# Attention edges cut by GpSimd on the exponentials instead of penalty products on TensorE

## What was changed

The score tiles at an edge get no second product. GpSimd sets the exponentials outside the mask to zero in place (`cut`, an `affine_select` over the key tile concerned). Key tiles are taken from the diagonal back to the farthest, in both branches. The values of a step with an edge tile are multiplied one step later than those of the others, and the exponentials have four buffers instead of three. The table of penalties and its load are gone. The layout in HBM and the rest of the kernel stay.

```diff
@@ def scores(l, i):
-                    mi = 0 if kt == qt else 1 if (br == 2 and kt == qt - 4) else None
-                    ins = e.matmul(PS(b), lhsT=Kall[:, key_set(br, g), kt * 128:(kt + 1) * 128], rhs=queries_of(qt, g),
-                                   start=True, stop=(mi is None))
-                    if mi is not None:
-                        ins = e.matmul(PS(b), lhsT=identb[:], rhs=mneg[:, mi, :], start=False, stop=True)
-                    ins.then_inc(*done("pe_done", ("filled",) + unit))
+                    e.matmul(PS(b), lhsT=Kall[:, key_set(br, g), kt * 128:(kt + 1) * 128], rhs=queries_of(qt, g),
+                             start=True, stop=True).then_inc(*done("pe_done", ("filled",) + unit))
@@ def values(l, i):
-                first = kts[0] == (max(0, qt - 4) if br == 2 else 0)
-                last = kts[-1] == qt
+                first = kts[0] == qt
+                last = kts[-1] == (max(0, qt - 4) if br == 2 else 0)
...
-                on.wait_ge(*point("p", l, i))
+                on.wait_ge(*point("cut" if edge_tile(i) is not None else "p", l, i))
@@ TensorE, def attend(l):
                     if i + 2 < len(STEPS):
                         scores(l, i + 2)
-                    values(l, i)
+                    if i and edge_tile(i - 1) is not None:
+                        values(l, i - 1)
+                    if edge_tile(i) is None:
+                        values(l, i)
@@ ScalarE, def exps(i):
-                    if i >= 3:
-                        on.wait_ge(*point("pv", l, i - 3))
+                    if i >= 4:
+                        on.wait_ge(*point("pv", l, i - 4))
@@ GpSimd, def attend(l):
+                def cut(i):
+                    r, _, _, _, kts = STEPS[i]
+                    j = edge_tile(i)
+                    tile = exp_buf(i)[:, j * 512:(j + 1) * 512].rearrange("p (h t) -> p h t", h=4)
+                    on.wait_ge(*point("p", l, i))
+                    if kts[j] == r // 2:
+                        e.affine_select(out=tile, in_=tile, pattern=[[0, 4], [1, 128]], compare_op=ALU.is_ge, fill=0.0,
+                                        base=0, channel_multiplier=-1).then_inc(*done("pool_done", ("cut", l, i)))
+                    else:
+                        e.affine_select(out=tile, in_=tile, pattern=[[0, 4], [-1, 128]], compare_op=ALU.is_ge, fill=0.0,
+                                        base=-1, channel_multiplier=1).then_inc(*done("pool_done", ("cut", l, i)))
...
                 for i, (r, j, n, br, kts) in enumerate(STEPS):
+                    if edge_tile(i) is not None:
+                        cut(i)
                     if i in CS_AT:
                         edge(CS_AT[i])
@@ buffers and steps
         def exp_buf(i):
-            return av((72 + i % 3 * 2) * KB, 2 * KB, BF16)
+            return av((72 + i % 4 * 2) * KB, 2 * KB, BF16)
@@ def row_steps():
-                for br, kts in ((2, list(range(max(0, qt - 4), qt + 1))), (1, list(range(qt + 1)))):
+                for br, kts in ((2, list(range(qt, max(-1, qt - 5), -1))), (1, list(range(qt, -1, -1)))):
                     row += [(br, kts[k:k + 2]) for k in range(0, len(kts), 2)]
@@
+        def edge_tile(i):
+
+            r, _, _, br, kts = STEPS[i]
+            at = [j for j, kt in enumerate(kts) if kt == r // 2 or (br == 2 and kt == r // 2 - 4)]
+            return at[0] if at else None
```

More of the change, by code:

```diff
@@ L154, in build_program @@
     tri_d = dram("c_tri", [128, 128], BF16)
-    mneg_d = dram("c_mneg", [128, 2, 512], BF16)
     krows_d = dram("c_krows", [32, 2, S], BF16)
@@ L171, in build_program @@
         tri = sb("tri", [128, 128], BF16)
-        mneg = sb("mneg", [128, 2, 512], BF16)
         fv = sb("fv", [128, 16, 2, 32], F32)
@@ L560, in attend @@
                         scores(l, i + 2)
-                    values(l, i)
+                    if i and edge_tile(i - 1) is not None:
+                        values(l, i - 1)
+                    if edge_tile(i) is None:
+                        values(l, i)
+                assert edge_tile(len(STEPS) - 1) is None
                 back(l, 31)
@@ L1336, in sync_program @@
                 e.dma_start(out=hv[:, tb, :, :], in_=x_d[tb]).then_inc(*landed(f"x_in{tb}", ("x", tb)))
-            consts = [(tri[:], tri_d), (mneg[:], mneg_d), (fv[:], fv_d), (identb[:], identb_d), (crope[:], crope_d),
+            consts = [(tri[:], tri_d), (fv[:], fv_d), (identb[:], identb_d), (crope[:], crope_d),
                       (vcaug[:, 0, 64:97], vcc_d), (vcaug[:, 1, 64:97], vcc_d)]
             for k, (dst, src) in enumerate(consts):
-                e.dma_start(out=dst, in_=src).then_inc(*landed("attn_in", *([("const",)] if k == 6 else [])))
+                e.dma_start(out=dst, in_=src).then_inc(*landed("attn_in", *([("const",)] if k == 5 else [])))
             for l in range(2):
@@ L1575, in _consts @@
     triS = (k[:, None] <= k[None, :]).astype(np.float32)
-    triW = (k[:, None] > k[None, :]).astype(np.float32)
-    tri = np.stack([triS, triW], 1)
-    mneg = np.stack([np.tile((1.0 - triS) * -30000.0, (1, 4)), np.tile((1.0 - triW) * -30000.0, (1, 4))], 1)
     krows = np.zeros((32, 2, S), np.float32)
@@ L1598, in _consts @@
         "c_rope": np.ascontiguousarray(rope, np.float32), "c_crope": np.ascontiguousarray(crope, np.float32),
-        "c_tri": np.ascontiguousarray(tri[:, 0]).astype(bf), "c_mneg": np.ascontiguousarray(mneg).astype(bf), "c_krows": krows.astype(bf),
+        "c_tri": triS.astype(bf), "c_krows": krows.astype(bf),
         "c_vcc": vcc.astype(bf), "c_fv": np.ascontiguousarray(fv, np.float32), "c_identb": np.eye(128, dtype=np.float32).astype(bf),
```

## The program it belongs to

```python
# 2 layers; D_MODEL 1024, SEQ 2048, 8 heads of 64 in 2 key groups, WINDOW 512
for l in range(DEPTH):
    h = h + 0.5 * mod[:, 0, 2] * _swiglu(n, ffn_w_in[l, 0], ffn_w_out[l, 0])
    ...
    y_a = _nsa(...)      # sparse attention, below
    y_b = _gmlp(...)     # chunked causal spatial gating
    merged = sigmoid(zga) * (y_a @ proj_a[l]) + sigmoid(zgb) * (y_b @ proj_b[l])
    h = h + mod[:, 1, 2] * (merged @ w_out[l])
    h = h + 0.5 * mod[:, 2, 2] * _swiglu(n, ffn_w_in[l, 1], ffn_w_out[l, 1])

# inside _nsa, for each block of 128 queries (tq: query positions):
#   o_cmp: attention over 127 compressed keys; its weights pick 16 of 32 key blocks of 64
#   selected branch, over the picked blocks:
m = (kpos <= tq)
s = where(m, q @ k_sel * scale, NEG); o_s = softmax(s) @ v_sel
#   window branch, d = query position - key position:
mw = (d >= 0) & (d < WINDOW) & (kp >= 0)
sw = where(mw, q @ k_win * scale, NEG); o_w = softmax(sw) @ v_win
o = g0 * o_cmp + g1 * o_s + g2 * o_w
```

## The kernel as it stood

| what | value |
|---|---|
| two timed runs | 3277.83 and 3775.63 us |
| profiled execution, its own time | 3275.47 us |
| span of its slowest core | 3273.6 us (cores: 3265.4 to 3273.6) |
| TensorE matmul (PE) busy | 3063.1 us, 94% |
| VectorE (DVE) busy | 1341.8 us, 41% |
| ScalarE (ACT) busy | 1145.7 us, 35% |
| GpSimd (POOL) busy | 238.1 us, 7% |
| penalty products (L523) | 176, between 705.9 and 2673.8 us |
| attention of layer 0 | about 704 to 1083 us |

### Its profile

One profiled execution on the slowest core, in us unless ns is written; L12 is line 12 of the kernel. 1 busy time (PEld: TensorE's weight loads), 2 busy tenths in 40 slices (PEclk: granted clock), 3 DMA queues, 4 the chain that ended last, 5 costly groups with the idle time before them and its releaser, 6 DMA issues.

```text
span 3273.6 us, 50656 instructions; the slowest of 8 cores (3265.4 to 3273.6 us)
## 1 busy us (share of the span) xinstructions
PE 3063.1 (94%) x18596; PEld 1473.5 (45%) x18596; DVE 1341.8 (41%) x2804; ACT 1145.7 (35%) x1719; POOL 238.1 (7%) x370
## 2 busy tenths in 40 slices
PE   4899999988898999999999999999788899999998
PEld 1344444534444444444444444454344444444443
DVE  2332316475554442322253232456655435332326
ACT  3301015247666641111160101343576654401013
POOL 1000001021000000000000000011110000000000
PEclk8999999899999999999999999999899999999999
DMA  9436265502212553443523513180031144422202
GB/s 210 68 58 97 44 97 149 117 1 53 46 27 59 116 84 58 68 81 56 89 37 65 84 26 52 65 176 26 17 70 33 27 123 72 71 46 39 39 7 103
DMA packets 55759, 225.77 MB, mean 69 GB/s; under 512 B 9696, under 2 KB 16032, under 8 KB 50080
## 3 DMA queue, kind: packets, MB, share of 16 engines
q0 software_dynamic: 37472, 152.80, 28.7%
q1 hardware_dynamic: 18048, 69.74, 6.7%
HBM read 341.73 MB, written 25.17 MB: 112 GB/s over the span
## 4 chain that ended last, share of the span: by engine, by line
PE 87%; DVE 5%; issue 3%; ACT 2%; DMA 2%; DVEq 0%; POOL 0%; ACTq 0%; POOLq 0%; SPq 0%
PE ps L270 77%; PE ps L520 4%; PE ps L537 2%; ACT arena L642 2%; PE ps L303 1%; DVE arena L859 1%; DMA hs<-hT 1%; DMA arena<-ada_w 1%; PE ps L523 1%; DVE hT L859 1%; PE ps L289 1%; DVE arena L869 1%; DVE hT L869 0%; DVE imp L869 0%; ACT nT L642 0%
## 5 line engine op out<-in xcount | busy, mean ns | idle before, releaser
L270 PE MATMUL ps<-nT,arena 128*128 128x512 bf16 x7424 | 1661.3, 382 | 72.2 <-ACT nT L642 25.3
L642 ACT ACTIVATE arena<-ps 128x512 f32<-128x512 f32 (+8 forms) x1112 | 777.9, 731 | 1771.8 <-PE ps L270 1595.0
L270 PEld LDWEIGHTS ps<-nT,arena 128*128 128x128 bf16 x7424 | 721.7, 98 | 940.8 <-issue 106.8
L270 PE MATMUL ps<-arena 128*128 128x512 bf16 (+1 forms) x3840 | 814.4, 369 | 5.1 <-DVE hT L869 4.4
L859 DVE TENSOR_TENSOR arena<-arena,ps 128x512 bf16<-128x512 f32 x352 | 242.0, 688 | 974.8 <-PE ps L270 954.5
L270 PEld LDWEIGHTS ps<-arena 128*128 128x128 bf16 (+1 forms) x3840 | 363.6, 98 | 417.4 <-issue 6.2
L869 DVE SCALAR_TENSOR_TENSOR hT<-ps,der,hT 128x512 f32<-128x512 f32 x448 | 336.3, 751 | 368.7 <-PE ps L270 368.2
L537 PEld LDWEIGHTS ps<-hT,arena 128*128 128x128 bf16 x3296 | 161.2, 98 | 126.9 <-issue 30.5
L537 PE MATMUL ps<-hT,arena 128*128 128x65 bf16 x3296 | 176.4, 194 | 9.1 <-DVE hT L859 9.0
L520 PE MATMUL ps<-arena,hT 128*128 128x512 bf16 x560 | 175.6, 379 | 0.5
L642 ACT ACTIVATE nT<-arena,modT,der 128x512 bf16<-128x512 f32 x192 | 145.7, 804 | 34.0 <-DVE arena L859 33.5
(11 more groups left out here) (98 smaller groups left out, 1291.8 us busy)
## 6 DMA issues: line engine op xcount, KB each, us to landing
arena<-ffn_w_in POOLq DMA_DIRECT2D x88, 512.0 KB, 6.7
arena<-mixw POOLq DMA_DIRECT2D x80, 512.0 KB, 7.2
arena<-ada_w POOLq DMA_DIRECT2D x72, 512.0 KB, 9.3
arena<-ffn_w_out POOLq DMA_DIRECT2D x8, 2048.0 KB, 19.7
hs<-hT SPq DMA_DIRECT2D x8, 2048.0 KB, 9.4
hT<-hs SPq DMA_DIRECT2D x8, 2048.0 KB, 11.3
hT<-x SPq DMA_DIRECT2D x4, 2048.0 KB, 22.2
arena<-c_rope SPq DMA_DIRECT2D x16, 512.0 KB, 6.4
```

Of the source, the lines that this page charges most:

```text
L270: ins = e.matmul(out, lhsT=lhsT, rhs=rhs, start=(i == 0), stop=(i == len(pairs) - 1))
L642: e.activation(out=out, in_=in_, func=func, **kw).then_inc(*done("act_done", *names))
```

## On the chip

Slower: a run takes 0.51% more time than it did.

The changed kernel takes 3293.7 us against 3279.4 us, the medians of all runs. The ratio is 1.0051, with a 95% interval of 1.004 to 1.0063, so it is slower by about 0.5%, or 17 us.

The account below looks back on a forecast made before the run. Attention was taken as bound in turn by the ScalarE/VectorE chain, ScalarE's exponentials, then TensorE. Products gain 16 plus 8 us, selects cost nothing, short rows lose 2: net 22 us from 3277.83, so 3256 us, range 3236 to 3280.

Parts of the forecast that it names:

- 24 us for the penalty products: Attention of both layers: removing 176 penalty products gains 16 us after 830 us and 8 us before it.
- I take off 2 us: Eight shortest rows (query tiles 0 and 1, both groups, two layers): result leaves a step later, transposes wait; 2 us lost.
- of the other 18 I count 8 us: Penalty products ahead of 830 us: 8 of their 18 us saved, since exponentials or VectorE set the pace there.
- so the select should be hidden: 88 GpSimd selects per layer, near 786 ns each, cost nothing: values come one step later, a fourth buffer spares ScalarE waiting.
- 16 us were forecast: Attention after 830 us, TensorE 90% busy: of 19 us of penalty products, 16 us come off the end.
- The forecast way to a slower end: Selects queue on GpSimd behind weight loads or another select, TensorE waits 0.4 us for each of 176: 3322 us; chance 0.04.

## Review

### Why the prediction was wrong

The forecast was 3256 us, 22 us faster, by a sum of three terms: 24 us for the penalty products, nothing for the selects, 2 us off for a delay in the shortest rows. The kernel became 17 us slower, 3293.7 us, ratio 1.0051 (1.004 to 1.0063). Built up run by run, against the kernel before: without penalty products and with nothing in their place it was 8 us faster; with the selects, and the values one step later in all but the first four rows of a layer, it was level (1 us slower); with the delay in those rows too it was 17 us slower. So the three terms measured 8, 9 off and 16 off.

**The main cause.** In the first four rows of each layer every step is an edge, so that the row's last values are multiplied one step late, right before TensorE needs the row's result for its transposes. There TensorE now idles for 2.0 to 2.9 us in each of the first three rows of layer 0. From the transposes of row 0 to those of row 3 it takes 24.0 us instead of 16.3, at a mean granted clock of 0.74 instead of 1.00 (of 2.4 GHz), and the eight products of a projection take 3.57 instead of 1.89 us in it, at 1.2 GHz. With all selects kept and only the values of these 16 steps multiplied in their own step, the kernel took 3279.7 us, ratio 1.0003: 16 us of the 17. With the delay in all edge steps but the penalty products in place of the selects it took 3293.8 us, ratio 1.0044, so the delay does it without any select. The selects without this delay gave no loss, but beside it they weigh as much: taking them out of the changed kernel gave back 23 us. With the first four rows wholly as before, neither delayed nor with selects, and the change in all others, the kernel took 3275.8 us (ratio 0.9989, 0.9978 to 1.0).

**Part of it is the clock.** Six useless products of 128x512 put ahead of the transposes of each of these rows, 48 in all, brought rows 0 to 7 from 51.2 to 43.9 us and from 51.5 to 44.9 us in the two layers, and the one run that counts took 3276.8 us (the changed kernel was never below 3288.4). Adding work saved time, and with it the granted clock of rows 0 to 3 of layer 0 rose from 0.74 to 1.00 and that of rows 3 to 7 from 0.81 to 1.00. Of the 15.6 us that rows 0 to 3 lose over both layers this gave back 6; about 10 stay at full clock, which are the wait itself and the useless products. The other 8 us came back in rows 3 to 7, where the changed kernel had lost only 4. The Trainium skill, "TensorE: Matmul & The Clock Gate", section "What's actually happening", says that the default state is throttled and that activity releases it; this pair of runs agrees.

**The step that failed first: "I take off 2 us" for the short rows.** The mechanism, that in these rows the result leaves a step later and the transposes wait for it, was named; its size was not 2 us but 16. A clock of 0.81 from 704 to 740 us was quoted, and no term of the sum was priced for what more idle time would do to it.

**The step "of the other 18 I count 8 us" failed in its sign.** The products ahead of 830 us were expected to give back 8 us. With selects and products both gone and the values in their step, rows 0 to 15 took 4 us more over both layers than before (2.3 us more, counted from the start of the attention), and the whole kernel gained 8 us (ratio 0.9975, 0.9964 to 0.9987) instead of 24. In this stretch TensorE waits on others anyway; with fewer products there, the granted clock of 740 to 760 and 760 to 780 us fell from 0.91 and 1.00 to 0.83 and 0.91, and rows 3 to 7 took 27.9 instead of 25.4 us.

**The step "so the select should be hidden" failed.** A select and the delay by a step were priced at nothing outside the shortest rows. The length of a select was as forecast or better, 0.66 us for 0.79, and TensorE hardly ever waited for GpSimd: the profile puts four of core 3's waits down to it in both layers, 3.8 us together. But beside a select VectorE's sums of two operands in SBUF are slower: 565 for 439 ns in the mean for one of 128x256, and 231 for 164 ns for the tiny products of gate and denominator. An operation of the same 128x256 with one operand in PSUM is not, 418 for 420 ns. That delays the draining of the accumulators and the row's result, and idle time and half clock follow: in rows 8 and 9 of layer 1 TensorE waited 1.69 us for the drained accumulator where it waited 0.34 us without selects, and the next eight products took 3.57 us instead of 1.89. Taking the selects out of the changed kernel gave a ratio of 0.9982 in place of 1.0051, 23 us, of which 13 lie in rows 7 to 15. The Trainium skill, "SBUF — State Buffer", section "Who interferes with whom", says that a VectorE instruction with two inputs in SBUF contends with a GpSimd instruction that reads SBUF, and that one with at most one such input, outside the modes that use two ports, does not; the two kinds of operations above agree with it.

The two costs are not additive. Without selects and products the delay cost 2 us of the total, which is not clear of noise (0.9982 for 0.9975), with either of them in place 14 to 16 us. The rows show where the difference goes: without selects and products the delay still cost 4.1 us in rows 0 to 3 of layer 0 (21.4 for 17.3 us), but rows 3 to 7 then took 23.6 us at a clock of 1.00 instead of 27.9 at 0.82. Where the clock falls in one stretch, it may stay up in the next; why it does so in one kernel and not in the other is not shown.

**What held.** A penalty product holds TensorE for 0.21 us, and in the second half of the attention, where TensorE is 90% busy at full clock, nearly all of it came off the end: rows 15 to 31 took 13 us less over both layers, 16 us were forecast. The forecast way to a slower end, selects queued on GpSimd behind weight loads with TensorE waiting for the values at 0.4 us for each, was not the one that happened. (Its 3322 us had a slip besides: 26 us were taken off for the gain, where the products had been counted at 24, which gives 3324.)

What stays open: how much of the selects' 23 us is VectorE's slower sums and how much the selects' own latency. The timelines show the first; no run separates the two. Nor was the new order of the key tiles, or the fourth buffer, run alone; every kernel but the one before has both.

### What to carry to other kernels

Where TensorE waits on a chain of small results, a product that is taken away may save nothing (here rows 3 to 7 took 27.9 us without the penalty products and 25.4 us with them), and an added wait can cost twice where it lowers the granted clock: itself, and the products behind it at half clock. Price a delay by the shortest case of the loop, where the consumer of the result comes at once, and leave that case undelayed. Before moving work to GpSimd, look at what VectorE does at the same moment and whether its operands both lie in SBUF.

### What was not expected of the hardware

- Filling a wait of TensorE with 48 useless products of 128x512 made rows 0 to 7 14 us shorter over both layers; their granted clock in layer 0 went from 0.74 (rows 0 to 3) and 0.81 (rows 3 to 7) to 1.00 in both.
- A select of 128x512 in bf16 on GpSimd took 0.66 us. Two VectorE operations on four numbers per partition took 1.15 us beside two selects on GpSimd and 0.27 us without them.
- A kernel with 37 us less to do on TensorE (176 products at 0.21 us, an estimate) was 8 us faster.
